# Second feed-forward matrix: the weight loads of the last stage are issued by ScalarE instead of SyncE

## What was changed

The function that issues the raw weight loads takes the engine as an argument. The loads of chunks 0 to 3 stay with SyncE. Those of chunks 4 to 111 move into ScalarE's loop over the chunks: in iteration c, behind the upper half of chunk c+2 and ahead of the quarters of that iteration. Their waits (for the last reader of the buffer: a sum on VectorE, or a chunk's lower half) move to ScalarE with them. For buffers that no sum reads, the iteration from which a load may be placed is one later than before (`used_at`). The loads of quarters, the stores of sums and the loads at the end stay with SyncE.

```diff
--- before.py
+++ after.py
@@ -731,7 +731,7 @@
             return w_raw[h // 2][:, HALF * (h % 2):HALF * (h % 2) + HALF]
 
         def used_at(c):
-            return c - (3 if c in SUM_OF else 2)
+            return c - (3 if c in SUM_OF else 1)
 
         def weight_slot(c, lower):
             j = c % 4
@@ -800,6 +800,30 @@
         def st_source(m, s):
             g, t = 1 + m // 4, m % 4
             return w_stream[40 + 8 * g + 2 * s + t // 2, t % 2]
+
+        def load_raw(eng, c):
+            p, np_, kq = CH[c]
+            if c < 4:
+                eng.wait_ge(lo_ready[1], PAIR_ST + N_ST)
+                eng.wait_ge(st_sum, SUM0 + 4 * N_ST)
+                eng.wait_ge(lo_ready[0], PAIR_ST + N_ST)
+            for x in NEEDS[c]:
+                eng.wait_ge(*((st_sum, SUM_OF[x]) if x in SUM_OF else (c_low, CUP0 + x + 1)))
+            w = [w_stream[44 + 8 * kq + np_, s] for s in range(2)]
+            k1, k2 = slice(0, HALF), slice(HALF, 2 * HALF)
+            if p == 5:
+                eng.dma_start(w_raw[HALVES[c][0] // 2][:], w[1]).then_inc(w_ld[HALVES[c][0]], 16)
+                return
+            one = w[0][:, k1] if p in (1, 6, 7) else w[0][:, k2] if p in (2, 3) else w[1][:, k2]
+            eng.dma_start(raw_half(HALVES[c][0]), one).then_inc(w_ld[HALVES[c][0]], 16)
+            if p == 7:
+                eng.dma_start(raw_half(HALVES[c][1]), w[1][:, k1]).then_inc(w_ld[HALVES[c][1]], 16)
+            if p == 3:
+                if (np_, kq) == (0, 0):
+                    for v in range(2):
+                        eng.wait_ge(f_st[v], FST0[v] + 16 * (8 + 8))
+                eng.dma_start(raw_half(HALVES[c][1]), sT[4 * np_ + kq]).then_inc(w_ld[HALVES[c][1]], 16)
+
 
         def half_of(hf):
             return slice(HALF * hf, HALF * hf + HALF)
@@ -1084,29 +1108,6 @@
                 source = qT[QP[p], j] if j >= 4 or p in (5, 6, 7, 4) else fT[j if p == 1 else 4 + j, :, half_of(1 if p == 3 else 0)]
                 sp.dma_start(at, source).then_inc(r_ld[h], 16)
 
-            def load_raw(c):
...
             late = []
             for i in range(len(SEQ) + 2):
                 now, late = late, []
@@ -1134,7 +1135,7 @@
                         load_quarter(u)
                 if (m, p) == (N_ST - 2, 3):
                     for c in range(4):
-                        load_raw(c)
+                        load_raw(sp, c)
                 if m == N_ST - 1 and p in (2, 6, 5, 7):
                     for u in range(2):
                         load_quarter(4 + 2 * (2, 6, 5, 7).index(p) + u)
@@ -1144,7 +1145,7 @@
                 if (m, p) == (N_ST - 1, 4):
                     for u in (12, 13):
                         load_quarter(u)
-            last_quarter, last_raw = 15, 3
+            last_quarter = 15
 
             def load_x1(r):
                 hf, q = divmod(r, 4)
@@ -1152,9 +1153,6 @@
                 sp.dma_start(x_end[:, 2 * q:2 * q + 2, t], x1T[2 * q:2 * q + 2, :, t].rearrange("k p s -> p k s")).then_inc(x1_back[r], 16)
 
             for c in range(-1, N_CH):
-                while last_raw + 1 < N_CH and last_raw + 1 <= c + 5 and all(used_at(x) <= c for x in NEEDS[last_raw + 1]):
-                    last_raw += 1
-                    load_raw(last_raw)
                 while last_quarter + 1 < 112 and LO_SLOT.get(ring_before(last_quarter + 1), -1) <= c:
                     last_quarter += 1
                     load_quarter(last_quarter)
@@ -1657,6 +1655,7 @@
                 for u in FRONT.get((m, p), []):
                     quarter_upper(u)
 
+            last_raw = 3
             for c in range(N_CH):
                 if c and CH[c - 1][2] == 3 and CH[c - 1][0] in (1, 5, 4):
                     p, np_, kq = CH[c - 1]
@@ -1674,6 +1673,9 @@
                     nc.scalar.activation(mixed_half(b, hf), chunk_bank(p, np_)[:], ACT.Copy).then_inc(ev_a, 1)
                 if c + 2 < N_CH:
                     chunk_upper(c + 2)
+                while last_raw + 1 < N_CH and last_raw + 1 <= c + 5 and all(used_at(x) <= c for x in NEEDS[last_raw + 1]):
+                    last_raw += 1
+                    load_raw(act, last_raw)
                 for u in PREP.get(c, []):
                     quarter_upper(u)
                 if c == 1:
```

## The computation

```python
for l in range(DEPTH):
    ...
    x = x + rms_norm(mixed, norm_g[l, 1])
    h = rms_norm(x, norm_g[l, 2])
    f = jnp.square(jax.nn.relu(h @ w_ff1[l])) @ w_ff2[l]   # 1024x1024 @ 1024x4096, then @ 4096x1024
    x = x + rms_norm(f, norm_g[l, 3])
```

## Baseline

| what | before |
|---|---|
| median of 3 runs | 1819.42 us (1816.75 to 1820.49) |
| profiled execution | 1817.88 us, span 1816.1 us |
| TensorE (PE) busy | 1798.2 us, 99% of the span |
| VectorE (DVE) busy | 1144.7 us, 63% |
| ScalarE (ACT) busy | 835.3 us, 46% |
| raw weight loads of 256 KB (w_raw from w_stream), all issued by SyncE | 112, median 4.3 us from issue to landing |
| loads and stores of the queue used by SyncE | 43.2% of 16 DMA engines' span |

### Its profile

One profiled execution on the slowest core, in us unless ns is written; L12 is line 12 of the kernel. 1 busy time (PEld: TensorE's weight loads), 2 busy tenths in 40 slices (PEclk: granted clock), 3 DMA queues, 4 the chain that ended last, 5 costly groups with the idle time before them and its releaser, 6 DMA issues.

```text
span 1816.1 us, 24359 instructions
## 1 busy us (share of the span) xinstructions
PE 1798.2 (99%) x9011; PEld 1454.2 (80%) x9011; DVE 1144.7 (63%) x1729; ACT 835.3 (46%) x1405; POOL 37.0 (2%) x60
## 2 busy tenths in 40 slices
PE   9999999999999999999999999999999999999998
PEld 7887777777788888888887888788888878887786
DVE  6724565676666666533546563778787876656667
ACT  7315565554443435342434343656444455524452
POOL 0000000000101010100000000000000000000000
PEclk9999999999999999999999999999999999999999
DMA  5233131231421232124334444454465577777767
GB/s 198 93 121 112 53 111 53 89 115 53 145 105 70 88 111 93 71 101 173 133 130 154 144 141 150 163 185 145 132 227 204 192 254 248 254 256 250 255 217 253
DMA packets 112740, 274.28 MB, mean 151 GB/s; under 512 B 12368, under 2 KB 12400, under 8 KB 112624
## 3 DMA queue, kind: packets, MB, share of 16 engines
q1 hardware_dynamic: 110320, 268.55, 43.2%
q10 hardware_dynamic: 2304, 4.20, 0.6%
HBM read 194.04 MB, written 78.66 MB: 150 GB/s over the span
## 4 chain that ended last, share of the span: by engine, by line
PE 89%; DVE 5%; DMA 4%; issue 1%; ACT 1%; SPq 0%; DVEq 0%; ACTq 0%
PE gemm L392 11%; PE gemm L394 11%; PE gemm L393 11%; PE gemm L818 3%; PE gemm L820 3%; PE gemm L819 3%; PE z L2026 2%; PE z L2029 2%; PE z L2030 2%; PE z L1782 2%; PE gemm L1983 2%; PE dn L1804 2%; PE gemm L1985 2%; PE gemm L1984 2%; DMA w_raw<-w_stream 2%; PE z L2057 1%
## 5 line engine op out<-in xcount | busy, mean ns | idle before, releaser
L392 PE MATMUL gemm<-act_hi,w_hi 128*128 128x512 f32 x832 | 348.6, 419 | 0.5 <-issue 0.5
L394 PE MATMUL gemm<-act_hi,w_lo 128*128 128x512 f32 x832 | 326.0, 392 | 0.0
L393 PE MATMUL gemm<-act_lo,w_hi 128*128 128x512 f32 x832 | 325.1, 391 | 0.0
L370 DVE TENSOR_TENSOR w_lo<-w_raw,w_hi 128x1024 fp32r<-128x1024 f32 x114 | 142.8, 1253 | 170.1 <-ACT w_hi L366 145.5
L394 PEld LDWEIGHTS gemm<-act_hi,w_lo 128*128 128x128 f32 x832 | 156.3, 188 | 34.9
L392 PEld LDWEIGHTS gemm<-act_hi,w_hi 128*128 128x128 f32 x832 | 157.2, 189 | 29.3 <-issue 4.8
L393 PEld LDWEIGHTS gemm<-act_lo,w_hi 128*128 128x128 f32 x832 | 157.5, 189 | 26.1 <-issue 1.4
L438 ACT ACTIVATE stage<-gemm,cols 128x512 f32<-128x512 f32 x104 | 71.6, 688 | 228.5 <-PE gemm L394 224.8
L366 ACT ACTIVATE w_hi<-w_raw 128x1024 fp32r<-128x1024 f32 x102 | 107.3, 1052 | 32.4 <-PE gemm L820 15.8
L2225 DVE TENSOR_TENSOR_SCAN a_P<-a_keep,a_P,a_floor 128x512 f32<-128x512 f32 (+3 forms) x96 | 94.0, 1008 | 37.6 <-ACT a_keep L1275 37.3
L818 PE MATMUL gemm<-act_hi,w_hi 128*128 128x512 f32 x256 | 101.0, 395 | 0.5 <-DVE w_lo L370 0.4
(11 more groups left out here) (500 smaller groups left out, 4043.5 us busy)
## 6 DMA issues: line engine op xcount, KB each, us to landing
w_raw<-w_stream SPq DMA_DIRECT2D x142, 512.0 KB, 4.1
projections<-stage SPq DMA_DIRECT2D x60, 512.0 KB, 2.9
w_raw<-w_stream SPq DMA_DIRECT2D x112, 256.0 KB, 4.3
hidden_quarters<-mixed SPq DMA_DIRECT2D x92, 256.0 KB, 4.0
sum_x<-hidden_quarters SPq DMA_DIRECT2D x50, 256.0 KB, 3.9
gate<-projections SPq DMA_DIRECT2D x48, 256.0 KB, 2.7
f_t<-hidden_quarters SPq DMA_DIRECT2D x44, 256.0 KB, 4.4
d_in<-projections SPq DMA_DIRECT2D x12, 512.0 KB, 5.8
```

The source lines that it names most:

```text
L370: nc.vector.tensor_tensor(w_lo[s][:], w_raw[s][:].rearrange("p (k c) -> p k c", k=KT), w_hi[s][:].bitcast(f32), ALU.subtract).then_inc(lo_ ...
L392: nc.tensor.matmul(g_bank[hf][:], w_hi[s][:, k, :], a_hi[:, k, t], start=(k == 0), stop=False)
L393: nc.tensor.matmul(g_bank[hf][:], w_hi[s][:, k, :], a_lo[:, k, t], start=False, stop=False)
L394: last = nc.tensor.matmul(g_bank[hf][:], w_lo[s][:, k, :], a_hi[:, k, t], start=False, stop=(k == KT - 1))
```

## Measured

The edit cost 1.2% of the run time.

The kernel got slower: 1840.38 us (median of 4 runs, 1838.27 to 1842.65) against 1818.28 us before, a ratio of 1.0122 (95% interval 1.0111 to 1.0134). The page of the profile after has a span 20.4 us longer, with the same number of instructions and nearly the same busy time of VectorE and ScalarE. TensorE's busy time is 6.7 us longer (1804.9 us against 1798.2); the rest of what grew is waiting.

A forecast was written before the change was run, and what follows sets the result against it. TensorE was taken to bound the last stage (2.70 us a chunk), buffer loads phase 7 (3.03 us); the new loop about equalled that, SyncE's gain and ScalarE's blocking nearly cancelled, giving 1820 us, range 1815 to 1827.

The forecast's parts named there:

- the new loop through ScalarE: Phase 7: sum, ScalarE's two issues, quarter's upper half, lower half on VectorE; 2.76 us a chunk, about 3.0 with handovers.
- the old one through the buffers: Phase 7: a sum frees a raw buffer pair, SyncE issues two loads, they land, next sum; 3.03 us a chunk.
- ScalarE's blocking: ScalarE waiting for sums before issuing loads may cost elsewhere as much as SyncE gains, one or two microseconds.
- the ring: Phase 7: sum, two issues on ScalarE, quarter's two halves, next sum; 0.69 + 0.76 + 0.62 + 0.69 = 2.76 us, about 3.0 with handovers.
- the old loop through a pair of buffers: Phase 7: two sums of one buffer pair begin 6.05 us apart, 3.03 us a chunk; the change does not shorten it.
- its slower case: Phase 7: the loop through ScalarE takes 3.3 us, 16 chunks lose 4.8 us, 1825 us; chance of slower 0.33.
- a dearer issue or late quarters: Phase 7: an issue costs ScalarE some 0.15 us more than SyncE, or quarters reach it late; loop then 3.3 us.
- SyncE, freed from the raw loads' waits: Quarters and stores go out up to 0.8 us a chunk earlier, which may give back one or two microseconds.
- ScalarE's standing at the waits: ScalarE held until sums free the buffers; may take elsewhere the one or two microseconds that SyncE gives back.

## Looking back

### Why the prediction was wrong

The prediction was 1820 us, within 1815 to 1827; the change took 1840.38 us. Two steps failed: it set the new loop through ScalarE equal to the old one through the buffers, and it gave the starts of the phases no term of their own, only one or two microseconds for ScalarE's blocking. In the profiled executions 4.9 us were lost around phase 7 and some 15 us elsewhere, 10.4 of them from the start of phase 3 on.

The main cause: the loads now go out later, as they stand in the order of an engine that computes and, for the first loads of two phases, one iteration later than before; and the time to issue them delays what stands behind. Three edits show it. With the raw loads of phase 3 alone given back to SyncE and to their old iterations, the changed kernel took 1830.21 us. With as many loads on ScalarE, but behind the quarters and squares of the iteration, it took 1831.44 us. In the kernel before, with SyncE issuing each load only when ScalarE has come to the new place and ScalarE making the new waits (1826.51 us), about the time of the issues spent on ScalarE made it 1832.78 us, some 6 us more.

The new place without the waits took 1827.28 us, 8 to 9 us above the kernel before (1818 us). That is a rough size: SyncE issued later there than ScalarE does in the changed kernel. Some 3 us of it came through TensorE's clock (my estimate): after waits it was at 1.2 GHz in two stretches of 3.41 us. How much of the later place is ScalarE's order and how much the later iteration was not tested. By these numbers 7 to 8 us remain open.

- *That VectorE's sum of raw weights, ScalarE's two issues behind it and the two halves of a quarter of the activations form a ring of about 3.0 us a chunk in phase 7.* Right, and well priced for its common round: the trace after shows 2.91 us, with TensorE at 2.72 us a chunk. Copies that only spend the issues' time gave the same 2.91 us. With two quarters to a chunk, as in ScalarE's iterations 57 to 64, or a finished bank for VectorE to add, the ring is 3.51 us (sums at 1671.11 and 1674.62); the prediction left these out.
- *That this ring is as much as the old loop through a pair of buffers (3.03 us a chunk), so that nothing changes.* This step failed first. The 16 chunks of phase 7 took 46.3 us before, 2.90 us each, and 51.3 us after, 3.21 each: seven of them took the ring's 2.91 us and five took 3.5 us or more. Chunks 60 to 80 took 4.9 us longer, which is by chance the size that the prediction gave to its slower case (3.3 us a chunk, 4.8 us): it named a dearer issue or late quarters, but an issue took 0.34 and 0.46 us on ScalarE against 0.33 and 0.43 us on SyncE, and the longer rounds were left out.
- *That only the loop of phase 7 needs a price, and ScalarE's blocking elsewhere one or two microseconds.* This step missed most of the loss. Three quarters of the 20 us lie elsewhere: 3.6 us in chunks 36 to 40, where phase 6 first comes in, and 10.4 us from the start of phase 3 (the last phase) on. The prediction looked at the running loop and not at the transitions, where the first loads of a phase must be issued ahead of need, and it put the later iteration of these loads at nothing. Before, SyncE issued the first load of phase 3 3.19 us ahead of ScalarE's copy of a finished bank, as soon as its buffers were free; now it stands in the next iteration, behind that copy, which waits for TensorE, and went out 2.84 us after its buffers were free. With these loads given back to SyncE and their old iterations (1830.21 us), phase 3 lost nothing.
- *That SyncE, freed from the raw loads' waits, gives back one or two microseconds.* No run shows it: with these waits put back on SyncE the changed kernel took 1842.54 us, no worse than 1840.38 by more than the runs vary (1838 to 1844).
- *That ScalarE's standing at the waits costs one or two microseconds.* Not by itself: the kernel before with these waits added to ScalarE took 1818.15 us. What costs is the time spent behind them (some 6 us) and loads that go out late.

One chain in phase 3 shows how these meet. A sum on VectorE waited 3.29 us for a landing, ScalarE stood at the sum with two loads to issue, a square that TensorE's total needs came behind them, and TensorE idled for 5.11 us; its clock fell to 1.2 GHz in this wait, and chunk 99 took 4.9 us where it took 3.1 before. Eight loads of 512 KB for the end of the layer, which SyncE had issued in 7.6 us, were in flight. Pacing them moved the loss to the later chunks of phase 3 and did not lessen it (1839.66 us), so they are not the cause of the whole.

What stays open: the kernel with SyncE issuing at the new place, ScalarE's waits and the time of the issues (1832.78 us) is still 7 to 8 us faster than the changed one. The two profiled executions are 5.0 us apart (1833.28 and 1838.27 us), and 4.1 of these lie in phase 3 (6.3 us lost there against 10.4). Two candidates were not told apart: the second queue's traffic beside SyncE's (two queues in place of one), and the order in which loads and ScalarE's computing interlock when the same engine does both. Raw loads of 256 KB land in a median of 4.1 us from ScalarE and 4.3 us from SyncE before, so a generally slower queue is not it. The Trainium skill says in "DMA: Bandwidth & Descriptors", section "Issuing engines are not separate DMA queues", that DMAs from several engines run on the same 16 DMA engines and interleave, and that a second issuing engine only saves the sequencer's time to initiate them, usually small beside the DMA. The trace agrees on the landing times (4.1 and 4.3 us). But 0.34 and 0.46 us of issuing, small beside 4 us, filled a quarter of a 2.91 us ring once they stood on the engine that computes.

### What to carry to other kernels

A DMA issue moved to a computing engine takes that engine's order with it: here the waits alone cost nothing, so check what stands ahead of the issue (above all an instruction that waits for TensorE), in which iteration it stands, and what stands behind it within one iteration, and add the issue's own time to that ring. Test each part of such a change by itself: here the later iteration was never tried alone. Look at the starts of phases as closely as at the steady loop; here they held more than half of the loss. And price a ring for its long rounds too, not only for the common one.

### What the runs showed of the hardware

- An issue of a 256 KB load took 0.33 to 0.49 us of ScalarE's order in most cases, once 1.41 us; on SyncE it took 0.33 and 0.43 us in the rows of the kernel before.
- ScalarE issued a load before instructions ahead of it in its program had started: that of chunk 33 at 1571.13, while the last two ahead of it, a quarter's and a chunk's upper half, started at 1571.42 and 1571.94.
- TensorE's granted clock fell to 1.2 GHz in a single wait of 5.11 us, and matmuls behind it started 0.43 us apart instead of 0.23; a wait of 2.79 us (kernel before with ScalarE's waits added) had 3.41 us at 1.2 GHz behind it.
- With the eight residual loads in flight at once, these 512 KB loads took a median of 11.2 us to land, against 5.9 us in the kernel before, where they were spread.
